# A ninth slot for the ring of expert weights in a hybrid decoder step

## What was changed

The ring has nine slots: seven buffers `wring` and the two in `zf`. The new buffer is slot 6 and takes the first chunk, without a wait; the next four wait for the branch product, two for its last gate, two for the output projection. The room comes from tiles that now share space: the router's weights, logits and selection lie in `m.masks`, `dup` in `m.peer`, `posT` and `wtT` in `y3`, the down bias `bdn` in `sg`, and the gain of the final norm `gf` in ring slot 2. So the down bias is loaded after the output projection instead of at the start, and the gain after item 30's last chunk has been used. The item loops have ten turns of three items (18 chunks, twice nine) in place of seven of four; the trace's 32 items are then all loaded by that loop at a distance of nine chunks, and the loop of single items is left with item 31's products.

```diff
-NSLOT = 8
-SLOT_ORDER = (0, 1, 2, 3, 6, 7, 4, 5)
+NSLOT = 9
+NSB = 7
+SLOT_ORDER = (6, 0, 1, 2, 3, 7, 8, 4, 5)
+PERIOD = 3
+ROUNDS = PERIOD * NCHUNK // NSLOT
...
-        g2, gf = sb("g2b", [128, 3, H]), sb("gf", [128, 3, H])
-        g2c, br, wr = sb("g2c", [128, KD]), sb("brb", [128, NE]), sb("w_r", [128, KD, NE])
+        g2 = sb("g2b", [128, 3, H])
+        g2c, br = sb("g2c", [128, KD]), sb("brb", [128, NE])
+        pl = m.masks[:, 0:NTOK + 64].rearrange("p (t n) -> p t n", t=NT)
+        eq = m.masks[:, 384:768].rearrange("p (t e k) -> p t e k", t=NT, k=K4)
+        wr = m.masks[:, 768:1024].rearrange("p (k e) -> p k e", k=KD)
+        gf = m.ring[SLOT_ORDER[3]][:, 0:3 * H].rearrange("p (h n) -> p h n", h=3)
...
-        posT = sb("posT", [NE, NT * 128])
+        posT = y3_words[0:NE, 0:NT * 128]
-        bdn = sb("bdn", [SLOT + NE, H])
-        wtT2 = sb("wtT", [SLOT + NE, NT * 128])
+        bdn = sg[0:SLOT + NE, :]
+        wtT2 = y3_words[0:SLOT + NE, NT * 128:2 * NT * 128]
...
-            for h in range(2):
-                sp.dma_start(bdn[h * SLOT:h * SLOT + NE, :], a.b_dn[0, :, h * H:(h + 1) * H]).then_inc(s_bias, 16)
...
-            load_gain(sp, gf, a.normf_g.rearrange("(o n) -> o n", o=1), s_gf)
             for n in range(NSLOT):
-                if n < 4:
-                    sp.wait_ge(s_pe, 2 * n + 2)
-                elif n < 6:
+                if 1 <= n < 5:
+                    sp.wait_ge(s_pe, 2 * n)
+                elif 5 <= n < 7:
                     sp.wait_ge(s_ev, KD)
-                else:
+                elif n == 7:
                     sp.wait_ge(s_po, PARTS)
+                    for h in range(2):
+                        sp.dma_start(bdn[h * SLOT:h * SLOT + NE, :], a.b_dn[0, :, h * H:(h + 1) * H]).then_inc(s_bias, 16)
                 load_chunk_of(sp, m, a, n // NCHUNK, n % NCHUNK, SLOT_ORDER[n])
...
-            with sp.Fori(0, QUADS) as q:
-                for j in range(2, 6):
+            with sp.Fori(0, TURNS) as q:
+                for j in range(2, 2 + PERIOD):
                     for ch in range(NCHUNK):
-                        sp.wait_ge(s_used, 4 * NCHUNK * q + (NCHUNK * j + ch + 1 - NSLOT))
-                        load_chunk_of(sp, m, a, 4 * q + j, ch, slot_of(j, ch))
+                        sp.wait_ge(s_used, PERIOD * NCHUNK * q + (NCHUNK * j + ch + 1 - NSLOT))
+                        load_chunk_of(sp, m, a, PERIOD * q + j, ch, slot_of(j, ch))
+            sp.wait_ge(s_used, NCHUNK * (PERIOD * TURNS + 1))
+            load_gain(sp, gf, a.normf_g.rearrange("(o n) -> o n", o=1), s_g)
...
-            with sp.Fori(4 * QUADS + 2, nw) as i:
+            with sp.Fori(PERIOD * TURNS + 2, nw) as i:
...
-            with pe.Fori(0, QUADS) as q:
-                for j in range(1, 5):
+            with pe.Fori(0, TURNS) as q:
+                for j in range(1, 1 + PERIOD):
                     slot = lambda ch: slot_of(j, ch)
-                    loaded = lambda ch: 16 * 3 * q + 16 * (round_of(j, ch) + 1)
-                    gate_up(4 * q + j, slot, loaded)
-                    down(4 * q + (j + 1), slot, loaded)
-            later = 4 * QUADS + 1
+                    loaded = lambda ch: 16 * ROUNDS * q + 16 * (round_of(j, ch) + 1)
+                    gate_up(PERIOD * q + j, slot, loaded)
+                    down(PERIOD * q + (j + 1), slot, loaded)
+            later = PERIOD * TURNS + 1
...
-            dve.wait_ge(s_gf, 48)
+            dve.wait_ge(s_g, 112)
```

More of the change, by code:

```diff
@@ L1761, in tail @@
     sem = m.sem
-    s_wo, s_g, s_xin, s_wr, s_gd, s_bias, s_gf = (sem("wout_in"), sem("g2_in"), sem("x_again_in"), sem("wr_in"), sem("ex_gate_done"),
-                                                       sem("expert_bias_in"), sem("gf_in"))
+    s_wo, s_g, s_xin, s_wr, s_gd, s_bias = (sem("wout_in"), sem("gains_in"), sem("x_again_in"), sem("wr_in"), sem("ex_gate_done"),
+                                                 sem("expert_bias_in"))
     s_sig, s_pe, s_ev, s_chain = sem("mg_sigmoid"), sem("mg_branch"), sem("mg_gated"), sem("tail_dve")
@@ L1785, in tail @@
     PER = 4
-    QUADS = 7
+    TURNS = 10
     SCATTER_BANKS = (6, 7, 4, 5, 0)
@@ L1807, in tail @@
     xe, atT = (carve(4 * 2 * SLOT).rearrange("p (k h s) -> p k h s", k=4, h=2) for _ in range(2))
-    y3 = halves(carve(3 * H // 2), 3)
+    y3_words = carve(3 * H // 2)
+    y3 = halves(y3_words, 3)
     oh = carve(NT * SLOT).rearrange("p (t s) -> p t s", t=NT)
@@ L1836, in tail @@
         ss, rstd = sb("ss2", [128, PARTS]), m.rstd
-        i4, dup = sb("i4", [128, NE]), sb("dup", [128, 2, 64])
+        i4, dup = sb("i4", [128, NE]), m.peer[:, :].rearrange("p (a b) -> p a b", a=2)
         tri_b, ones_b, tri2 = sb("tri_b", [128, 128], BF), sb("ones_b", [128, 128], BF), sb("tri2", [64, 2, 64])
-        pl = sb("logitsT", [128, NT, 128])
         lg = sb("lg", [128, NT, NE])
@@ L1845, in tail @@
         w4 = sb("w4", [128, NT, K4])
-        eq = sb("eq", [128, NT, NE, K4])
         eqw_words = sb("eqw", [128, NT * NE * K4])
@@ L2067, in _ @@
             pe.matmul(m.bank[7][0:1, 32:33], ext[:, :], m.ones[0:NE, 0:1], start=True, stop=True).then_inc(s_cumx, 1)
-            pe.wait_ge(s_bias, 80)
             pe.wait_ge(s_ohe, 1)
@@ L2075, in scatter_bias @@
             def scatter_bias():
+                pe.wait_ge(s_bias, 80)
                 pe.wait_ge(s_wTe, 3)
@@ L2424, in _ @@
                 if 1 < f < 7:
-                    dve.wait_ge(s_bias, 80)
+                    dve.wait_ge(s_bias, 48)
                     split_bias(f - 2)
@@ L2694, in hybrid_step @@
             attend_sample(nc, m, a)
-        allocate_ring(nc, m, c, NCHUNK)
+        allocate_ring(nc, m, c, NSB)
         m.s_slot = [m.sem(f"chunk{i}_in") for i in range(NSLOT)]
```

## The program it belongs to

```python
def expert_ffn(xe, wgu, bgu, wd, bd):       # D_MODEL 1024, D_EXPERT 1024, 32 experts
    gu = xe @ wgu + bgu
    gate = jnp.minimum(gu[..., :D_EXPERT], SWIGLU_LIMIT)
    up = jnp.clip(gu[..., D_EXPERT:], -SWIGLU_LIMIT, SWIGLU_LIMIT)
    glu = gate * jax.nn.sigmoid(gate * SWIGLU_ALPHA)
    return ((up + 1.0) * glu) @ wd + bd

def moe(x, w_router, b_router, w_gu, b_gu, w_dn, b_dn):
    logits = (xf @ w_router + b_router).astype(jnp.float32)   # 320 tokens
    top_v, top_e = lax.top_k(logits, TOP_K)                   # 4 of 32
    top_w = jax.nn.softmax(top_v, axis=-1)
    ...                                                       # sort by expert, run, weigh, add up

h = h + moe(rmsnorm(h)); y = rmsnorm(h, normf_g)
```

## Where the time went without the edit

| what | value |
|---|---|
| measured time, median of three | 1584.07 us |
| profiled execution, span from first to last instruction | 1582.3 us |
| TensorE busy, expert products at `L2154` + `L2195` | 1504.8 us (95%), of which 360.5 + 100.8 + 170.1 + 56.7 us |
| DMA on the queue of SyncE | 482.79 MB |
| chunk from issue to landing, median | 32.7 us (`w_gu`), 34.5 us (`w_dn`) |
| chain that ended last, by engine | PE 32%, DMA 30%, DVE 3% |
| gain of the final norm (`gf`): issued / first used | 568.1 us / 1574.6 us |

### One profiled run, no edit

The page is one execution under the profiler, slowest core; times in us unless marked ns, Lnnn a source line. Parts: engine busy times, 40 slices in busy tenths (PEclk is TensorE's granted clock), DMA queues, the critical chain, the costliest instruction groups (busy, mean ns, idle before and its releaser), DMA issues.

```text
span 1582.3 us, 22108 instructions
## 1 busy us (share of the span) xinstructions
PE 1504.8 (95%) x8596; PEld 707.8 (45%) x8596; DVE 545.4 (34%) x1183; ACT 316.1 (20%) x710; POOL 53.1 (3%) x121
## 2 busy tenths in 40 slices
PE   8999999999989999999999999999999999999996
PEld 5556655666856674433333333333333333333332
DVE  4511333444457232623232332322322322322323
ACT  2301221334335301311111111111111111111112
POOL 2440000000000000000000000000000000000000
PEclk9999999999999999999999999999999999999998
DMA  7883446161554694899999999999999999999995
GB/s 248 319 317 90 138 169 135 54 206 84 167 170 144 151 333 201 319 381 426 427 427 427 429 426 429 427 428 427 429 426 429 427 428 427 427 429 427 428 427 220
DMA packets 99772, 507.33 MB, mean 321 GB/s; under 512 B 19186, under 2 KB 57446, under 8 KB 73956
## 3 DMA queue, kind: packets, MB, share of 16 engines
q1 hardware_dynamic: 95582, 482.79, 77.0%
q0 software_dynamic: 4080, 23.73, 4.2%
q10 hardware_dynamic: 54, 0.05, 0.0%
HBM read 499.39 MB, written 28.06 MB: 333 GB/s over the span
## 4 chain that ended last, share of the span: by engine, by line
PE 32%; DMA 30%; DVE 3%; issue 1%; SPq 0%; ACT 0%; DVEq 0%
DMA wring<-w_gu 25%; PE bank L2154 14%; PE bank L2195 8%; DMA zf<-w_gu 4%; PE bank L2004 3%; PE bank L2015 2%; PE bank L2096 2%; PE bank L1987 1%; DVE zf L2525 1%; DVE zf L2527 1%; DVE zf L2523 1%; DMA wring<-w_branch_n 1%; PE bank L2024 0%; PE bank L1983 0%; PE bank L2129 0%
## 5 line engine op out<-in xcount | busy, mean ns | idle before, releaser
L2154 PE MATMUL bank<-wring,zf 128*64 128x512 f32 x1600 | 360.5, 596 | 25.1 <-DMA wring<-w_gu 24.6
L2154 PEld LDWEIGHTS bank<-wring,zf 128*64 128x64 f32 x1600 | 108.8, 136 | 250.5 <-issue 192.5
L2507 DVE SCALAR_TENSOR_TENSOR x<-bank,wt,x 128x512 f32<-128x512 f32 x155 | 104.9, 743 | 196.7 <-PE bank L2096 196.7
L2195 PE MATMUL bank<-wring,zf 128*64 128x512 f32 x768 | 170.1, 595 | 0.7
L2238 ACT ACTIVATE zf<-bank 128x512 f32<-128x512 f32 (+1 forms) x133 | 75.8, 594 | 316.2 <-PE bank L2195 214.9
L2154 PE MATMUL bank<-zf 128*64 128x512 f32 x448 | 100.8, 596 | 6.3 <-DMA zf<-w_gu 6.3
L2513 DVE TENSOR_TENSOR zf<-bank,zf 128x512 f32<-128x512 f32 x32 | 22.1, 692 | 224.5 <-ACT zf L2238 224.5
L2195 PEld LDWEIGHTS bank<-wring,zf 128*64 128x64 f32 x768 | 53.4, 137 | 98.9 <-issue 96.9
L963 PE MATMUL bank<-uT,w_slots 128*128 128x320 f32 x256 | 77.9, 451 | 1.2 <-ACT zf L1110 1.2
L2096 PE MATMUL bank<-zf,eqw 64*128 64x512 bf16 x558 | 69.3, 380 | 0.0
L2004 PE MATMUL bank<-zf,wring 128*128 128x320 f32 x240 | 65.1, 433 | 1.6 <-DMA wring<-w_branch_n 1.3
(11 more groups left out here) (534 smaller groups left out, 1692.8 us busy)
## 6 DMA issues: line engine op xcount, KB each, us to landing
wring<-w_gu SPq DMA_DIRECT2D x100, 2048.0 KB, 32.7
wring<-w_dn SPq DMA_DIRECT2D x48, 2048.0 KB, 34.5
zf<-w_gu SPq DMA_DIRECT2D x28, 2048.0 KB, 32.8
zf<-w_dn SPq DMA_DIRECT2D x16, 2048.0 KB, 34.4
w_slots<-w_in SPq DMA_DIRECT2D x11, 2048.0 KB, 10.5
kv_linear<-cache_kv POOLq DMA_DIRECT2D x64, 256.0 KB, 4.1
kv_stage<-kv_linear SPq DMA_DIRECT2D x16, 1024.0 KB, 9.1
w_slots<-w_in SPq DMA_DIRECT2D x4, 1024.0 KB, 7.8
```

The costliest lines, as they stand in the source:

```text
L2154: last = pe.matmul(half(2 + gu, h), xe[:, k % 4, k // 4, :], m.ring[slot(k // 2)][:, o:o + H], start=False, stop=(k == KD - 1))
L2195: last = pe.matmul(half(4, h), atT[:, k % 4, k // 4, :], m.ring[slot(4 + k // 4)][:, o:o + H], start=(k == 0), stop=(k == 7))
L2507: dve.scalar_tensor_tensor(part(r), m.bank[SCATTER_BANKS[r]][:, :], wt[:, r // 2, bass.ds(i - 1, 1)], part(r), ALU.mult, ALU.add).then_inc ...
```

## Expected

Expert-weight DMA was taken to bound the kernel: stream start, plus 192 chunks, plus standstills. The ninth slot saves one 4.90 us chunk: 1584.07 - 4.90 = 1579.2 us, range 1577.5 to 1581.2.

## Measured

New time over old: 1.0065, so slower.

The change made the kernel slower: 1594.55 us (median of four runs, 1592.36 to 1595.53) against 1583.95 us for the kernel before in the same comparison, a ratio of 1.0065 with a 95% interval of 1.0053 to 1.0077, that is 10.6 us more. 1579.2 us had been forecast.

What follows compares the result with a forecast made beforehand.

Steps and rivals of the forecast that it cites:

- the start of the weights' stream: First term of the forecast time: when the expert-weight stream begins; no separate size was given.
- 192 chunks: Second term: the expert chunks streamed, six per item, each 4.90 us of transfer.
- its standstills: Third term: stream stops after it has begun, a 37.2 us queue wait after about 612 us, then 670 to 680 us.
- The size of the slot's gain: Past 680 us the stream is one chunk further with the ninth slot, 4.90 us, kept to the end.
- its place: The ninth slot puts one more chunk into the stream's first gap, after about 612 us; the second gap stays.
- The first half: At the first gap, after about 612 us, a ninth slot free from the start puts in one more chunk.
- The second half: Later releases, by the same uses, each let in the chunk after, so past 680 us the lead stays 4.90 us.
- The strongest way to slower: At the end, the late gain lands some 10 us after the final scaling wants it, giving 1589; slower had chance 0.04.
- the moved tiles: Moved bias and gain loads are small: bias lands before it is needed, gain is queued behind the last chunks.
- The DMA engines ran full: From the second item on the DMA engines are never idle: 428 GB/s at full share through 980 to 1540 us.
- the wider distance in the last items: Wider spacing in the last two items brings nothing, as they too are 29.4 us apart today.

## Looking back

### Why the prediction was wrong

**The main cause: an item that nobody computes is loaded.** The prediction summed the time as the start of the weights' stream (the chunks of expert weights that SyncE's queue loads one after the other), 192 chunks, and its standstills. The 192 was the step that failed. The change made the loop of turns cover all items that this data has, so the queue's last loop, of single items, was left with the bounds 32 and 32, and the prediction took it for empty without a reason given. Its body ran once: 198 chunks were loaded, 519.90 MB moved instead of 507.33. The six chunks that nobody uses take 29.4 us of the DMA engines (12.58 MB at 428 GB/s) and outlast the products and the final norm, and the output stores landed 17.8 to 18.8 us after their issue, in the kernel before 2.0 to 2.6. With that loop taken out and nothing else changed the kernel took 1578.9 us instead of 1594.55, so the dead item costs 15.7 us; loaded in the kernel before, where nothing else was changed, a dead item cost 12.7 us. The count could not be read from the trace of before, where that loop has two items to load.

**Net.** The ninth slot brings 5.2 us: 1583.91 to 1578.66 with nine turns of three items in place of ten, where the loop of single items has items to load and nothing dead is loaded. A dead item in the kernel before costs 12.7. The gain of the final norm, which the changed kernel asks for ahead of the dead chunks, cost 3.8 where it was put into the stream by itself. From these three the changed kernel would be 11.3 us slower; 10.6 were measured. That the gain's load makes up the 3.0 us between 12.7 and 15.7 was not tried in the changed kernel, but the rate there falls to 288 GB/s where the gain lands.

**Where the cost is and is not.** Not all of 29.4 us shows, since a part passes behind the last products and the norm: with three dead chunks instead of six the kernel took 1579.89 us, about 1 us more than with none. And it does not lie only in the stores' place behind the chunks: issued from ScalarE's queue they still needed 16.2 us in the median to land, and the kernel, which then waits for the dead chunks at its end, took 1595.46 us.

**The size of the slot's gain was right, its place only in part.** One chunk, 29.40 / 6 = 4.90 us, was forecast, and 5.2 us were measured. The prediction had the lead come from the gap of the stream at 612 to 637 us, which the ninth slot would fill, and had it kept because each later use lets in the chunk after. The first half was wrong: with nine turns, nine slots and the seventh chunk held back, so that the gap stays as empty as before, the kernel took 1578.4 us, no worse. The second half is what counts, at the last standstill, near 672 us: there the ring is full, the next chunk is let in by the same use in each kernel, and with nine slots it is the chunk after. That chunk's loading early or late before that point made no difference. As both halves are worth one chunk, the right size did not tell them apart.

**The strongest way to slower that was named did not happen.** The gain of the final norm, asked for late, was to land some 10 us after the final scaling wants it. In the changed kernel it landed by 1558 us, 9 us before it was first used at 1567.0. It is as late in the kernel with nine turns and the gain behind the last chunk, which is 5.2 us faster than before; and the moved tiles, bias and gain alone, with eight slots, took 1583.39 us against 1583.91, no difference. The gain costs time only where chunks stand behind it: asked for three items early the kernel with nine turns took 1582.46 us instead of 1578.66.

**What held.** The DMA engines ran full from about 680 us to the last chunk (427 to 431 GB/s in both kernels). The moved tiles cost nothing (1583.39 us), and the wider distance in the last items brings nothing (1578.9 us at nine chunks, 1578.66 at six). The turns of three items were not tried by themselves.

### What to carry to other kernels

When a change moves the bounds of a loop, work out its trip count for the data at hand, equal bounds above all, and check it in the trace by the number of transfers and the bytes of the queue before any other cause is looked for. Transfers that nobody needs are not free at the end of a kernel: what of them outlasts the computing delays the output stores. In a stream that keeps the DMA engines full to its end, as here, look for the last point where the stream stood still: the ninth slot was worth one chunk there, and filling the gap before it was worth nothing.

### What the runs showed of the hardware that was not expected

**A dip of TensorE's clock in the first item, in some executions only.** The changed kernel's last gate/up chunk came 7.56 us earlier in the trace than before, not 4.90. It had begun its first expert product 0.89 us earlier (644.65 against 645.54 us). A further 1.64 us lie between the first item's gate/up products and its down products; with the slot's 4.90 that is 7.43. The chain in order of time, of the kernel before and then of the changed kernel:

```profile
656.70 7.02 PE bank L2154 x32
...
671.37 7.02 PE bank L2195 x32
```

```profile
655.82 7.02 PE bank L2161 x32
...
668.85 7.02 PE bank L2202 x32
```

The windows there, again before and then changed:

```profile
666.00:668.00 2.00, 2.00 (x10) 0.77 (x10) 0.64 (x5) 0.00 (x0) 0.00 (x0) 0.50 1.07 455
```

```profile
666.00:668.00 2.00, 1.90 (x17) 0.73 (x13) 0.05 (x1) 0.70 (x2) 0.00 (x0) 1.00 1.00 422
```

From the end of one product to the start of the next it is 7.65 us (663.72 to 671.37) at a clock that falls to 0.50, the level of 1.2 GHz, and 6.01 us (662.84 to 668.85) at the full clock, though TensorE is busy for 2.00 and 1.90 us of the 2 shown. Of the ten kernels' profiles six have such a dip, some 3 us at 0.50 between 665 and 671 us, and four have none. The kernel before has it and that with the moved tiles alone has not; with nine slots that with nine turns has it and the changed kernel has not. So it does not go with the change. The stream stands still soon after and waits for these down products, so the dip is carried on: of the two kernels with nine turns, the one without the dip was still 1.81 us ahead at 1445 us, before its early gain landed. That this spreads the runs of one kernel fits: in one set of 22 runs of the kernel before, the eight of 1582.25 us and less had a mean granted clock of 0.996 or 0.997, the others 0.992 to 0.995. In the other set the two go together less clearly, and each kernel has one profile, so it was not shown.

**A small broadcast load was dear in a full stream.** The gain is one row of memory, written to all 128 partitions, 0.75 MB in all. Where it landed inside the stream, the engines moved 307 GB/s for 5 us, and it cost 3.7 us in the profiles and 3.8 in the medians, where its bytes at 428 GB/s are 1.8.
